# VectorE turns K and the first V block of later rounds, in a two-layer hybrid decoder trunk

**Profiler page.** How to read it: one execution, slowest core, us unless ns; L and a number is a source line. 1 busy time by engine, 2 the same in 40 slices (tenths; PEclk the granted TensorE clock), 3 DMA queues, 4 the chain that set the end, 5 groups by cost and what they waited for, 6 DMA issues and landing times.

```text
span 2730.8 us, 37067 instructions
## 1 busy us (share of the span) xinstructions
PE 2713.6 (99%) x13246; PEld 2258.0 (83%) x13246; DVE 1767.3 (65%) x2441; ACT 1410.7 (52%) x2005; POOL 91.5 (3%) x81
## 2 busy tenths in 40 slices
PE   9999999999999999999999999999999999999998
PEld 7888888888888888888888887888888888888887
DVE  5554677666666666658696968656656666666444
ACT  5444555444444444458787777644454444444443
POOL 0000000000000000001111111000000000000000
PEclk9999999999999999999999999999999999999999
DMA  7565466666666666666464655556666666666664
GB/s 253 157 198 147 154 196 190 196 193 194 192 193 192 193 191 196 193 188 191 153 190 153 189 174 178 177 178 189 195 191 194 192 192 192 192 193 193 209 193 159
DMA packets 264463, 510.92 MB, mean 187 GB/s; under 512 B 20480, under 2 KB 20736, under 8 KB 264080
## 3 DMA queue, kind: packets, MB, share of 16 engines
q1 hardware_dynamic: 260368, 494.54, 60.0%
q0 software_dynamic: 3152, 11.57, 1.4%
q10 hardware_dynamic: 816, 3.15, 0.3%
HBM read 503.91 MB, written 5.28 MB: 186 GB/s over the span
## 4 chain that ended last, share of the span: by engine, by line
PE 97%; DVE 2%; ACT 0%; issue 0%; DVEq 0%; DMA 0%; SPq 0%; ACTq 0%
PE acc L601 30%; PE acc L607 30%; PE acc L602 30%; PE aux L845 1%; PE aux L684 1%; DVE wlo L1526 1%; PE aux L857 1%; PE aux L850 1%; PE aux L831 1%; PE aux L839 0%; DVE arena L1999 0%; DVE arena L2002 0%; DVE arena L1961 0%; DMA x<-in_x 0%; PE aux L742 0%
## 5 line engine op out<-in xcount | busy, mean ns | idle before, releaser
L1526 DVE TENSOR_TENSOR wlo<-wraw,whi 128x1024 fp32r<-128x1024 f32 x928 | 1140.4, 1237 | 749.8 <-ACT whi L1046 746.9
L1046 ACT ACTIVATE whi<-wraw 128x1024 fp32r<-128x1024 f32 x928 | 978.6, 1059 | 1108.6 <-PE acc L607 1070.1
L601 PE MATMUL acc<-whi,hT_hi 128*128 128x512 f32 x2624 | 1034.2, 394 | 0.5 <-ACT arena L1056 0.5
L602 PE MATMUL acc<-whi,hT_lo 128*128 128x512 f32 x2624 | 1022.8, 390 | 0.0
L607 PE MATMUL acc<-wlo,hT_hi 128*128 128x512 f32 x2624 | 702.8, 390 | 2.2 <-DVE wlo L1526 2.2
L607 PEld LDWEIGHTS acc<-wlo,hT_hi 128*128 128x128 f32 x2624 | 492.5, 188 | 106.8 <-DVE wlo L1526 4.0
L601 PEld LDWEIGHTS acc<-whi,hT_hi 128*128 128x128 f32 x2624 | 493.3, 188 | 102.0 <-ACT arena L1056 0.8
L602 PEld LDWEIGHTS acc<-whi,hT_lo 128*128 128x128 f32 x2624 | 493.3, 188 | 99.7
L601 PE MATMUL acc<-whi,arena 128*128 128x512 f32 x1072 | 417.2, 389 | 0.0
L602 PE MATMUL acc<-whi,arena 128*128 128x512 f32 x1072 | 417.0, 389 | 0.0
L607 PE MATMUL acc<-wlo,arena 128*128 128x512 f32 x1072 | 286.5, 389 | 0.0
(11 more groups left out here) (270 smaller groups left out, 1176.6 us busy)
## 6 DMA issues: line engine op xcount, KB each, us to landing
wraw<-in_l_w_in SPq DMA_DIRECT2D x304, 512.0 KB, 4.3
wraw<-in_l_w_gate SPq DMA_DIRECT2D x176, 512.0 KB, 4.5
wraw<-in_l_w_up SPq DMA_DIRECT2D x176, 512.0 KB, 4.4
wraw<-in_l_w_down SPq DMA_DIRECT2D x176, 512.0 KB, 4.5
wraw<-in_l_w_out SPq DMA_DIRECT2D x96, 512.0 KB, 4.6
arena<-decay_sums POOLq DMA_DIRECT2D x16, 512.0 KB, 5.2
o_rounds<-arena POOLq DMA_DIRECT2D x3, 1024.0 KB, 5.3
arena<-o_rounds ACTq DMA_DIRECT2D x3, 1024.0 KB, 5.3
```

The source lines that it names most:

```text
L601: nc.tensor.matmul(pair[m], hi[:, k, tok], wh, start=first, stop=False)
L602: nc.tensor.matmul(pair[m], lo[:, k, tok], wh, start=False, stop=False)
L1046: nc.scalar.activation(whi[:, s, :], wraw[:, s, :], ACT.Copy).then_inc(hi_done, 1)
L1526: V.tensor_tensor(wlo[:, s, :], wraw[:, s, :], whi[:, s, :].bitcast(F32), ALU.subtract).then_inc(lo_done, 1)
```

**Old kernel.**

| what | value |
|---|---|
| median of 3 runs | 2732.66 us |
| the profiled execution's own time | 2732.95 us |
| its span in the profile | 2730.8 us |
| TensorE busy, matmuls | 2713.6 us, 99% of the span |
| VectorE busy | 1767.3 us, 65% |
| ScalarE busy | 1410.7 us, 52% |
| TensorE waiting for VectorE's splits, in all | 2.2 us, 2 times |
| TensorE waiting for x from memory, in all | 6.8 us, 2 times |

**Computes.**

```python
proj = h @ w_in                                   # (256, 2048) @ (2048, 12352)
qkv, z, b_pre, a_pre = _split(proj, L1_SPLITS)
qkv = jax.nn.silu(_causal_depthwise_conv(qkv, conv_w))        # four taps along the tokens
q, k, v = _split(qkv, [GDN_QK_W, GDN_QK_W, GDN_V_W])          # 16 q/k heads, 32 v heads of 128
...
o = _gated_delta_chunkwise(to_chunks(q), to_chunks(k), to_chunks(v), log_alpha, beta)
o = _head_rmsnorm(o) * norm_w
return (o.reshape(bsz, s, GDN_V_W) * silu(z)) @ w_out
```

**Patch.** Four things change.

- K and V0 of rounds 1 to 3 are turned by VectorE, in 16 transposes of 32 rows by 32 columns each, into two tiles in SBUF, at steps 30 to 33 (K) and 36 to 38 (V0) of the round before; TensorE no longer turns them. The convolution of the next round's K moves from its step 0 to step 36 of the round before, ahead of o1. Round 0 stays with TensorE.
- At the start, x's first 512 columns come in two loads, two constants are loaded by ScalarE's queue instead of SyncE's, and x is turned and split in parts of 256 columns, the later ones inside the units (between the high and the low products).
- In the last round, GpSimd gates one z block less; VectorE does it.
- At the end, two of the 8 stores are issued by ScalarE's queue.

```diff
-Z_GATED = {2: 164, 3: 167, 4: 173, 5: 181, 6: 189}
+Z_GATED = {1: 159, 2: 164, 3: 167, 4: 173, 5: 181, 6: 189}
...
+        conv_in = lambda r, b: flat((k_turned, v_turned)[b]) if b < 2 and r else (aux[0], aux[1], aux[0], aux[0])[b]
...
 # SyncE, the first loads
-            sp.dma_start(const[:, 0:P], ...); sp.dma_start(gains[:], ...)
-            first_x(0)
+            first_x(0, 2 * P, x_in[0])
             first_unit(w0, L0_COLS[0], 0)
-            first_x(1)
+            first_x(2 * P, NB, x_in_late)
...
 # TensorE
-                if s == -1:
+                if s == -1 and r == 0:
                     conv_transposes(K, aux[0])
-                if s == 0:
+                if s == 0 and r == 0:
                     conv_transposes(V0, aux[1])
                 if s == 4:
+                    if r:
+                        pe.wait_ge(end_act, END_ACT(r - 1, "vn1"))
                     pe.wait_ge(conv_sum, TOK_AT(r, K))
                     token_major(K, aux[0])
+                    if r:
+                        pe.wait_ge(end_dve, END_DVE(r - 1, "o1"))
+                    else:
+                        pe.wait_ge(conv_sum, TOK_AT(r, V0))
                     products(4, aux[1])
...
 # ScalarE
-                if s == 0:
+                if s == 0 and r == 0:
                     tap(K)
+                if s == 35 and r < ROUNDS - 1:
+                    tap(K, r + 1)
...
+            for n in (0, 2):
+                act.wait_ge(epi_step[1][n], 1)
+                act.dma_start(out[P:2 * P, n * NB:(n + 1) * NB], x[:, 1, n * NB:(n + 1) * NB]).then_inc(out_done, 16)
...
 # VectorE
-                if s == 0:
+                if s == 0 and r == 0:
                     conv(K)
...
+                if 30 <= s < 34 and r < ROUNDS - 1:
+                    if s == 30:
+                        dve.wait_ge(acc_read[0], (BLOCK0["l1"] + 4 * (r + 1)) // 2 + 1)
+                    for cols in range(4):
+                        a = turn_blocks(k_turned, qkv[:, :, 0:NB], s - 30, cols)
+                    if s == 33:
+                        a.then_inc(k_turns, 1)
...
+                if 36 <= s < 39 and r < ROUNDS - 1:
+                    if s == 36:
+                        conv(K, r + 1)
+                        dve.wait_ge(acc_read[1], (BLOCK0["l1"] + 4 * (r + 1) + V0) // 2 + 1)
+                    first, last = ((0, 4), (4, 10), (10, 16))[s - 36]
+                    for k in range(first, last):
+                        a = turn_blocks(v_turned, qkv[:, :, NB:2 * NB], k // 4, k % 4)
+                    if s == 38:
+                        a.then_inc(v_turns, 1)
                 if s == 36:
                     dve.wait_ge(end_psum, END_PSUM(r, "o1"))
                     V.tensor_tensor(o_r[:, 1, :], aux[1][:, :], flat(qs[:]), ALU.add).then_inc(end_dve, 1)
```

More of the change, by code:

```diff
@@ L163 @@
 TOK_AT = counts(K, V0, Q, V1)
+CONV_TR_AT = lambda r, b: b + 1 if r == 0 else 2 * r + 1 + b
 GRAM_AT = counts("kk", "kq")
@@ L256, in build @@
         vT = C["decay"].rearrange("p (t n) -> p t n", n=SEQ)
-        zs = [at((36 if n < 2 * (ROUNDS - 1) else 64) * KB, [P, M, NB]) for n in range(2 * ROUNDS)]
+        k_turned = at(36 * KB, [P, 4, SEQ])
+        v_turned = at(40 * KB, [P, 4, SEQ])
+        zs = [at((40 if n == 1 else 36 if n < 2 * (ROUNDS - 1) else 64) * KB, [P, M, NB]) for n in range(2 * ROUNDS)]
         EA, T = (at(48 * KB, [P, M, HV, P]) for _ in range(2))
@@ L295, in build @@
         aux = [ctx.enter_context(nc.psum_tensor(f"aux{i}", [P, 2 * NB], F32)) for i in range(2)]
-        conv_psum = (aux[0], aux[1], aux[0], aux[0])
-        first_xt = [aux[0], acc[1][:].rearrange("p m n -> p (m n)")] * 2
+        conv_in = lambda r, b: flat((k_turned, v_turned)[b]) if b < 2 and r else (aux[0], aux[1], aux[0], aux[0])[b]
         aux4 = [aux[i // 2][:, (i % 2) * NB:(i % 2 + 1) * NB] for i in range(4)]
+        first_xt = [aux4[0], aux4[1], acc[1][:, 0, :], acc[1][:, 1, :]] * 2
         raw_in = [sem(f"raw_in{i}") for i in range(SLOTS)]
@@ L314, in build @@
         first_sq = sem("first_sq")
+        x_in_late = sem("x_in_late")
+        first_tr = sem("first_tr")
         first_hi = sem("first_hi")
+        first_lo = sem("first_lo")
         xlo_done = sem("xlo_done")
@@ L334, in build @@
         conv_tr = sem("conv_tr")
+        k_turns = sem("k_turns")
+        v_turns = sem("v_turns")
         conv_tap = sem("conv_tap")
@@ L448, in gate_columns, with first_x @@
                              w.rearrange("(k p) n -> p k n", p=P)[:, :, col:col + GW[layer]]).then_inc(gw_in, 16)
[L451 to L455, removed]
+            def first_x(lo, hi, landed):
+                sp.dma_start(x[:, :, lo:hi], A["x"].rearrange("a (m p) n -> p (a m) n", p=P)[:, :, lo:hi]).then_inc(landed, 16)
             w0, w1 = A["l0_w_in"], A["l1_w_in"]
-            first_x(0)
+            first_x(0, 2 * P, x_in[0])
             first_unit(w0, L0_COLS[0], 0)
-            first_x(1)
+            first_x(2 * P, NB, x_in_late)
             first_unit(w0, L0_COLS[0], 1)
-            first_x(2)
+            first_x(NB, 2 * NB, x_in[1])
             first_unit(w0, L0_COLS[0], 2)
+            first_x(2 * NB, 3 * NB, x_in[2])
             first_unit(w0, L0_COLS[0], 3)
-            first_x(3)
+            first_x(3 * NB, 4 * NB, x_in[3])
             for j in (4, 5):
@@ L508, in _ @@
             phase("dn1", 2, 1, 2, down1)
[L509 to L512, removed]
+            for m, n in ((0, 1), (0, 0), (0, 2), (0, 3), (1, 1), (1, 3)):
+                sp.wait_ge(epi_step[m][n], 1)
+                sp.dma_start(out[m * P:(m + 1) * P, n * NB:(n + 1) * NB], x[:, m, n * NB:(n + 1) * NB]).then_inc(out_done, 16)
             sp.wait_ge(out_done, 16 * 4 * M)
@@ L554, in gdn @@
                 if r == ROUNDS - 1:
[L555 to L560, removed]
+                    pool.wait_ge(o_loaded[0], 16)
+                    pool.wait_ge(acc_read[0], (BLOCK0["l1"] + Z_BLOCK) // 2 + 1)
+                    o = o_z[0][:, :, 0:NB]
+                    nc.gpsimd.tensor_tensor(o, o, zs[0][:], ALU.mult).then_inc(gated, 1)
                 pool.wait_ge(leaf_set, LEAF_AT(r, "T"))
@@ L608, in lo_products, with gemm_block @@
                 return mm
-            def gemm_block(name, base_u, base_b, hi, lo, slot0, parity, midway=None, fresh=False, between=None, tiles=range(64)):
+            def gemm_block(name, base_u, base_b, hi, lo, slot0, parity, midway=None, fresh=False, between=None, tiles=range(64), within=None):
                 upb = UPB[name]
@@ L620, in gemm_block @@
                         hi_products(pair, tiles[2 * j] + kk, hi, lo, slot, kk, j == 0 and kk == 0)
+                    if within is not None:
+                        within(slot0 + j)
                     pe.wait_ge(lo_done, base_u + (j + 1))
@@ L686, in transposes, with body @@
                 return mm
-            def body(name, i, n_body, hi, lo, midways, fresh=(), between=None, tiles=range(64)):
+            def body(name, i, n_body, hi, lo, midways, fresh=(), between=None, tiles=range(64), within=None):
                 for b in range(n_body):
@@ L692, in body @@
                                i * (n_body // 2) + (BLOCK0[name] + b) // 2, hi, lo, b * upb, b % 2,
-                               midways[b], b in fresh, between, tiles)
+                               midways[b], b in fresh, between, tiles, within)
             xs_tile = lambda m, t: xs[:, m, t * P:(t + 1) * P]
@@ L885, in level_tt @@
                     per_head(to, lambda h: T[:, c, h, :], lambda h: Q1[:, c, h, :]).then_inc(lev_psum, 1)
-                if s == -1:
+                if s == -1 and r == 0:
+                    pe.wait_ge(gate_step, GATE_AT["sums_exp"])
+                    conv_transposes(K, aux[0])
+                if s == 0 and r == 0:
+                    conv_transposes(V0, aux[1])
+                if s == 4:
                     if r:
                         pe.wait_ge(end_act, END_ACT(r - 1, "vn1"))
-                    else:
-                        pe.wait_ge(gate_step, GATE_AT["sums_exp"])
-                    conv_transposes(K, aux[0])
-                if s == 0:
+                    pe.wait_ge(conv_sum, TOK_AT(r, K))
+                    token_major(K, aux[0])
                     if r:
                         pe.wait_ge(end_dve, END_DVE(r - 1, "o1"))
[L896 to L900, removed]
+                    else:
+                        pe.wait_ge(conv_sum, TOK_AT(r, V0))
                     products(4, aux[1])
@@ L963, in _, with x_part_split, first_transposes, within_first @@
             pe.wait_ge(first_in, 16 * 2)
[L964 to L968, removed]
+            def x_part_split(h):
+                pe.wait_ge(xlo_done if h % 2 else first_lo, h // 2 + 1)
+            def first_transposes(h):
+                if h == 1:
+                    pe.wait_ge(x_in_late, 16)
+                else:
+                    pe.wait_ge(x_in[h // 2], 16)
+                if h >= 4:
+                    x_part_split(h - 4)
```

(77 more changed lines are left out.)

**Effect.** About level: a run takes 0.27% more time than it did.

The changed kernel takes 2740.82 us (median of 10 runs, 2739.65 to 2742.36) where the kernel before takes 2733.04 us (10 runs in the same comparison): a ratio of 1.0027, 95% interval 1.0019 to 1.0035. It is slower by about 7.8 us. The profiled execution has a span of 2739.8 us against 2730.8.

What follows compares the result with a forecast made beforehand. TensorE, busy 99% of the span, was taken to set the time. Transposes removed (6.2 us) less 1 for stalls, plus 1.7 at the start and 0.5 at the end, gave about 7.3 us: 2725.4 us, range 2722.4 to 2729.4.

Steps and rivals of the forecast that it cites:

- the stall of TensorE: At each border between rounds, TensorE waits for the split behind V0's convolution (about 1378.4 us, wanted about 1378): 0 to 1 us.
- The idle 6.68 us ahead of o1: VectorE's idle time ahead of o1, which K's convolution of 4.77 us was to fill.
- The strongest way to the other side: VectorE's lateness runs on behind V0's convolution, costing TensorE 4 us per border; start gains nothing: about 2738 us; slower, chance 0.05.
- TensorE's 6.2 us for six blocks: K and V0 of three rounds leave TensorE: six blocks of eight transposes, about 1.0 us each, 6.2 us gained.
- K's part: K's 7 us of transposes on VectorE at each border between rounds fall where VectorE idles.
- The start: At the kernel's start, a half-sized first load issued about 0.9 us earlier and smaller splits save 1.5 to 2 us.
- The end: At the kernel's end, sharing the last four stores between two queues gives about 0.5 us.
- The gating: Gating moved from GpSimd in the last round should show nothing, as TensorE does not wait there.
- The sum itself: Over the whole kernel: 6.2 less 1 for stalls, plus 1.7, plus 0.5, given as about 7.3 us gained.

**Why the prediction was wrong.**

The prediction was 2725.4 us, faster by 7.3; measured were 2740.82 us, slower by 7.8. The main cause of the loss is where V0's 7 us of turns stand in VectorE's queue: at the border (the end of one DeltaNet round, where the next begins), behind K's convolution, where VectorE has no idle time left, so that everything behind them comes late to TensorE. With V0 turned by TensorE and the rest of the change kept, the kernel took 2726.6 us; with VectorE's turns put back into that kernel as idle work, into a tile that nobody reads, 2738.1 us; with V0 turned by VectorE alone, but two steps earlier, in its idle time, 2724.5 us. The place alone is worth 16.3 us.

The step that failed is the stall of TensorE that the prediction put at 0 to 1 us per border, 1 us in all; the three borders cost 4.6, 5.5 and 5.8 us. It was reckoned from one row, the first split (VectorE's low part of a weight unit, which TensorE needs for the last 4 of the unit's 12 matmuls) behind V0's convolution, at 1378.4 us against about 1378 wanted. Four things were wrong in it.

- It looked at one split. The split ahead of it, which stands between V0's turns and V0's convolution, was the first to come late: it was done at 1374.33 us instead of 1370.5, and TensorE wanted it at 1373.4 instead of 1375.0. That cost 1.0 us of the 4.6 at the first border.
- The split that it did look at came at 1380.8, not 1378.4. The prediction let K's convolution begin when VectorE becomes idle, at about 1354. But K's tap had moved as well, to ScalarE, ahead of the high part that VectorE's next split needs: that high part began at 1354.18 instead of 1351.72, and K's convolution at 1356.39. The idle 6.68 us ahead of o1, the round's last output, were real, but 2.4 of them could not be used. In the changed kernel this split held nobody up, as TensorE was by then late itself and began to use it at 1383.42.
- Splits were taken as the only thing that TensorE gets from there. It also needs K's SiLU at step 4 of the next round, where it turns K back. The input was ready at 1361.2 us, but ScalarE takes its work in order: V0's tap was waiting for the last turn until 1373.1, and the SiLU, with a table load of 1.28 us, ended at 1377.2. TensorE waited 1.75 us for it, and step 4 began 2.0 us late. The Trainium skill says in "PSUM — Partial Sum Buffer", section "Engine vs sequencer instructions", that the queues of ScalarE and VectorE are strictly first in, first out. The trace agrees: the SiLU that began at 1376.1 behind the tap began at 1368.7 when it was put ahead of it. In that order the kernel took 2737.1 us: so this is 3.7 us of the loss, the half clock behind it included. The splits stayed late.
- A stall was counted once. TensorE's granted clock fell behind two of the three stalls (0.60 over step 4 of the first border, 0.50, that is 1.2 GHz, in the third), and step 4's 24 instructions took 4.17 us instead of 2.58 at the first border: the last 1.6 us of its 4.6.

The strongest way to the other side, as the prediction had it (VectorE's lateness runs on and costs 4 us at each border, and the start gains nothing: 2738 us), is nearly what happened in size: 4.6, 5.5 and 5.8 us gross at the three borders (the net loss of 2.8, 3.7 and 4.0 us, plus the 1.8 us of transposes that TensorE no longer has at each). Its way was only in part the one that it names: in the first border the late split is 1.0 us of it and the SiLU with the slower clock the rest, and only with the SiLU put ahead of the tap was the loss all splits. It was given a chance of 0.05. That VectorE was already behind there, with three splits in a row behind V0's convolution, was read rightly, though the first of them was done 3.1 us before TensorE used it at 1380.42; adding 7 us to a queue with no more room than that should have been the likely case.

The other terms:

- TensorE's 6.2 us for six blocks: too large, mechanism right. With K and V0 both turned in VectorE's idle time, the three borders shortened by 5.3 us, 0.88 per block and not 1.04: a block's busy time overlaps the next product, which in the kernel before began at 1364.92, 0.80 us after the block that began at 1364.12 and is shown as 1.04 us long.
- K's part, that its 7 us fall where VectorE idles: right. With K turned by VectorE and V0 by TensorE the kernel took 2726.6 us, and 2729.8 with neither.
- The start, 1.5 to 2 us: somewhat too large, and uncertain. Over the profiled executions of the six kernels that have it, it gave 1.3 us on average, from a loss of 0.2 (the changed kernel) to a gain of 2.8; with only the start, the gating and the stores changed it gave 1.2. TensorE's first transposes now wait for the constants, which come by ScalarE's queue, until 4.7 to 6.1 us; what begins earlier is partly handed back, as more transposes are left to do inside the units.
- The end, 0.5 us for sharing the stores between two queues: 0.2 in the trace.
- The gating, nothing: wrong by about 2 us, in the kernel's favour. The reason given, that TensorE does not wait there, was a misreading: TensorE was not waiting for GpSimd, but VectorE was slowed by it (see the last section), and TensorE waited 1.88 us for a split that VectorE then made late, at 1696.28. With the block gated by VectorE and both turnings undone that wait is 0.34 us.
- The sum itself: 6.2 less 1, plus 1.7, plus 0.5 makes 7.4, not 7.3, which changes nothing here.

**What to carry to other kernels.**

Work moved off the bounding engine must go into idle time of the engine that takes it, read from the brackets of that stretch; a share of 65% over the program says nothing where three splits already follow each other without a gap. Count also how long before its use each later piece of work was ready, since that margin is all that can be used up: here it was 4.5 us for the split that came late first, and the change made that split 3.8 us later and TensorE 1.6 us earlier. Follow every consumer of the late engine through all in-order queues: here a ready SiLU stood behind a waiting tap. And place the work by when its input is ready, not by when its output is needed: two steps earlier the same turns turned a loss of 7.8 us into a gain of 8.6.

**What the runs showed of the hardware.**

TensorE's clock: the same stall was followed by a fall of the granted clock in one border and not in the next. In the changed kernel each border holds a wait of 0.8 to 0.9 us for a split and then one of 1.75 us for the SiLU. In the 2.30 us that end with the second wait TensorE was busy for 0.56, 0.55 and 0.56 us in the first, second and third border; the granted clock behind it was 0.60, 1.00 and 0.50. With V0 turned on both engines, three waits of 2.69 us each were followed by 0.56, 0.69 and 1.00. What decides which stall is followed by the fall, these runs do not show. Where it fell, at the first and third border of the changed kernel, step 4 took 4.17 and 4.25 us; where it did not, 2.61.

GpSimd and VectorE: in the kernel before, one small VectorE operation took 2.39 us, while the same kind around it took 0.30. These are VectorE's and GpSimd's rows of that stretch, from two views of the kernel before's timeline.

```profile
1675.01 0.30 DVE L2002 TENSOR_TENSOR arena<-arena,arena 128x136 f32<-128x136 f32 x1
1675.38 2.39 DVE L1999 TENSOR_TENSOR arena<-arena,arena 128x128 f32<-128x128 f32 x1
1677.85 0.29 DVE L2002 TENSOR_TENSOR arena<-arena,arena 128x128 f32<-128x128 f32 x1
```

```profile
1675.22 2.40 POOL L560 TENSOR_TENSOR arena<-arena,arena 128x1024 f32<-128x1024 f32 x1 [14.47 <-ACT arena L1062]
```

GpSimd's gating of one z block ran from 1675.22 to 1677.62, and the VectorE operation that began inside it ended 0.15 us after it. With that block gated by VectorE, the same operation (128x128, behind the one of 128x136) took 0.29 us. The Trainium skill says in "SBUF — State Buffer", section "SBUF: two separate sides", that VectorE, with two inputs in SBUF, and GpSimd share a pair of ports that one of them holds for a whole instruction. The row agrees. In all kernels that gate this block on VectorE, 1.6 to 2.7 us came back in this stretch, though the gate itself is more work for VectorE.
